# Attention results copied out of PSUM a whole bank at a time, sums transposed afterwards in SBUF

### What does this kernel compute?

```python
def attend(q, k, v, scale):
    ...
        s = jnp.einsum('bqhgd,bkhd->bhgqk', qblk, kf)
        p = jax.nn.softmax(s, axis=-1)
        return jnp.einsum('bhgqk,bkhd->bqhgd', p, vf)
    ...

def diff_attention(q, k, v, p, lam_init):
    ...
    o1 = attend(q[..., 0, :], k[..., 0, :], v, scale)
    o2 = attend(q[..., 1, :], k[..., 1, :], v, scale)
    o = rmsnorm(o1 - lam * o2, p['diff_subln_g']) * (1.0 - lam_init)

def token_mixers(h, p, lam_init, ctx, angs):
    ...
    o_ssm, hT_re, hT_im = ssm_mixer(u, h0_re, h0_im, p)
    ...
    mixed = jnp.concatenate([o_diff, o_gqa, o_ssm, o_mla], axis=-1).astype(h.dtype)
    return mixed @ p['w_out'], own + (hT_re, hT_im)
```

### What was edited?

A bank of a unit is now copied out by one 128x512 instruction instead of a 64x512 transposition and a 64x512 copy. The first bank goes to `Ob`, the second to `Db`. A new piece of VectorE work (`cs`) then transposes the sums' halves in place in SBUF, the reciprocals read from both buffers, and `rt` first copies the second output from `Db` to `Ob`. The last two units (`ON_ACT`) stay as they were. The planner gets the new pieces and lengths, so all the orders of the stage can differ.

```diff
-        put(("ce", u), "dve", 1.4, pre, 0)
-        put(("co", u), "dve", 1.4, [("ce", u)], 0)
+        whole = u not in ON_ACT
+        put(("ce", u), "dve", 0.7 if whole else 1.4, pre, 0)
+        put(("co", u), "dve", 0.7 if whole else 1.4, [("ce", u)], 0)
...
-            put(("rr", u), "dve", 0.45, [("co", u)], 1)
-            put(("rt", u), "dve", 0.7, [("rr", u)], 1)
+            put(("cs", u), "dve", 1.3, [("co", u)], 1)
+            put(("rr", u), "dve", 0.53, [("cs", u)], 1)
+            put(("rt", u), "dve", 1.1, [("rr", u)], 1)
...
             b = bank(obank(u, i))
+            if u not in ON_ACT:
+
+                dve.tensor_copy((Ob, Db)[i][u % 2], b).then_inc(*v_un.mark((l, u, i)))
+                return
             here, there = slice(64 * i, 64 * i + 64), slice(64 - 64 * i, 128 - 64 * i)
-            if u in ON_ACT:
-                dve.tensor_copy(Db[u % 2][here, :], b[there, :])
-            else:
-
-                dve.transpose(out=Db[u % 2][there, :], in_=b[there, :])
+            dve.tensor_copy(Db[u % 2][here, :], b[there, :])
             dve.tensor_copy(Ob[u % 2][here, :], b[here, :]).then_inc(*v_un.mark((l, u, i)))
+        elif op[0] == "cs":
...
+            dve.transpose(out=O[64:128, :], in_=O[64:128, :])
+            dve.transpose(out=S[0:64, :], in_=S[0:64, :]).then_inc(*v_un.mark((l, "cs", u)))
         elif op[0] == "rr":
...
-                dve.reciprocal(r16[u % 2][here, :], Db[u % 2][there, 0:512:32]).then_inc(*v_un.mark((l, "rr", u, i)))
+                dve.reciprocal(r16[u % 2][here, :], (Ob, Db)[i][u % 2][there, 0:512:32]).then_inc(*v_un.mark((l, "rr", u, i)))
         elif op[0] == "rt":
...
+            dve.tensor_copy(Ob[u % 2][64:128, :], Db[u % 2][64:128, :]).then_inc(*v_un.mark((l, "vo", u)))
+            for w in sDVE.new((v_un, (l, "vo", u))):
+                dve.wait_ge(*w)
             dve.transpose(out=Db[u % 2], in_=r16[u % 2].unsqueeze(2).to_broadcast([128, 16, 32])).then_inc(*v_un.mark((l, "rt", u)))
```

More of the change, by code:

```diff
@@ L1628, in dve_aux @@
             b = bank(obank(u, i))
+            if u not in ON_ACT:
+                dve.tensor_copy((Ob, Db)[i][u % 2], b).then_inc(*v_un.mark((l, u, i)))
+                return
             here, there = slice(64 * i, 64 * i + 64), slice(64 - 64 * i, 128 - 64 * i)
-            if u in ON_ACT:
-                dve.tensor_copy(Db[u % 2][here, :], b[there, :])
-            else:
-                dve.transpose(out=Db[u % 2][there, :], in_=b[there, :])
+            dve.tensor_copy(Db[u % 2][here, :], b[there, :])
             dve.tensor_copy(Ob[u % 2][here, :], b[here, :]).then_inc(*v_un.mark((l, u, i)))
+        elif op[0] == "cs":
+            u = op[1]
+            O, S = Ob[u % 2], Db[u % 2]
+            for w in sDVE.new((v_un, (l, u, 1))):
+                dve.wait_ge(*w)
+            dve.transpose(out=O[64:128, :], in_=O[64:128, :])
+            dve.transpose(out=S[0:64, :], in_=S[0:64, :]).then_inc(*v_un.mark((l, "cs", u)))
         elif op[0] == "rr":
             u = op[1]
-            for w in sDVE.new((v_un, (l, u, 1)), *([(v_un, (l, "rt", u - 2))] if u >= 2 else [])):
+            for w in sDVE.new((v_un, (l, "cs", u)), *([(v_un, (l, "rt", u - 2))] if u >= 2 else [])):
                 dve.wait_ge(*w)
```

### Where does the old version spend its time?

One profiled execution on the slowest core, in us unless ns is written; L12 is line 12 of the kernel. 1 busy time (PEld: TensorE's weight loads), 2 busy tenths in 40 slices (PEclk: granted clock), 3 DMA queues, 4 the chain that ended last, 5 costly groups with the idle time before them and its releaser, 6 DMA issues.

```text
span 1912.5 us, 25490 instructions; the slowest of 8 cores (1895.1 to 1912.5 us)
## 1 busy us (share of the span) xinstructions
PE 1588.8 (83%) x7766; PEld 714.5 (37%) x7766; DVE 1069.2 (56%) x1965; ACT 880.4 (46%) x1263; POOL 510.9 (27%) x658
## 2 busy tenths in 40 slices
PE   1668668776887999999998777887788999999995
PEld 0343224333233344444443322334332444444442
DVE  6663658994453666565335257699734473242334
ACT  3635468776682432111124466787777431202123
POOL 4255505775111002232310310377710100000000
PEclk9878789998998999999999888899999999999997
DMA  9854614445427152323232840534531502223203
GB/s 172 224 143 115 81 37 85 106 88 84 102 66 147 36 111 45 67 48 86 67 87 105 178 92 0 113 82 91 86 90 45 118 15 45 55 45 78 45 1 132
DMA packets 91108, 163.14 MB, mean 85 GB/s; under 512 B 36336, under 2 KB 55408, under 8 KB 84704
## 3 DMA queue, kind: packets, MB, share of 16 engines
q0 software_dynamic: 37616, 76.11, 25.0%
q1 hardware_dynamic: 53360, 85.40, 13.8%
HBM read 195.55 MB, written 42.01 MB: 124 GB/s over the span
## 4 chain that ended last, share of the span: by engine, by line
PE 55%; DVE 17%; issue 9%; DMA 7%; POOL 5%; ACT 5%; SPq 0%; DVEq 0%; ACTq 0%; POOLq 0%
PE pp L1938 17%; PE pp L1914 16%; PE pp L1488 5%; PE pp L1509 4%; DMA Ur<-wada 4%; PE pp L1892 3%; DVE Qr L817 2%; PE pp L1597 2%; PE pp L1235 2%; DVE Xr L1698 2%; DVE Xr L1635 1%; DVE Xr L1619 1%; PE pp L633 1%; ACT Nr L627 1%; DVE Qr L1401 1%
## 5 line engine op out<-in xcount | busy, mean ns | idle before, releaser
L1522 ACT ACTIVATE Xr<-pp 128x1024 bf16<-128x1024 f32 x416 | 411.2, 1023 | 144.4 <-PE pp L1488 137.8
L1914 PE MATMUL pp<-Hr,Vr 128*128 128x512 bf16 x1536 | 341.5, 383 | 0.0
L1938 PE MATMUL pp<-Kr,Vr 128*128 128x512 bf16 x1536 | 338.0, 382 | 0.0
L1924 ACT ACTIVATE Vr<-pp 128x512 bf16<-128x512 f32 x192 | 114.3, 597 | 442.2 <-PE pp L1914 429.9
L1509 PE MATMUL pp<-Xr,Vr 128*128 128x512 bf16 (+1 forms) x896 | 262.2, 374 | 47.1 <-DVE Xr L1635 47.1
L1488 PE MATMUL pp<-Qr,Kr 128*128 128x512 bf16 (+1 forms) x896 | 258.2, 377 | 31.0 <-DVE Qr L1401 15.8
L1947 DVE SCALAR_TENSOR_TENSOR Xr<-pp,mod_sb,Xr 128x512 f32<-128x512 f32 x192 | 143.1, 750 | 161.7 <-PE pp L1938 160.8
L1914 PEld LDWEIGHTS pp<-Hr,Vr 128*128 128x128 bf16 x1536 | 151.1, 99 | 182.7 <-issue 6.0
L1938 PEld LDWEIGHTS pp<-Kr,Vr 128*128 128x128 bf16 x1536 | 150.8, 98 | 182.4 <-issue 4.7
L1930 DVE TENSOR_TENSOR Kr<-Vr 128x512 bf16<-128x512 bf16 x192 | 90.1, 477 | 192.9 <-ACT Vr L1924 192.8
L1235 PE MATMUL pp<-Hr,Xr 128*128 128x512 bf16 x480 | 130.7, 425 | 21.2 <-DVE Xr L1361 10.7
(11 more groups left out here) (215 smaller groups left out, 2036.8 us busy)
## 6 DMA issues: line engine op xcount, KB each, us to landing
Vr<-w POOLq DMA_DIRECT2D x32, 1024.0 KB, 10.4
Ur<-wada POOLq DMA_DIRECT2D x80, 256.0 KB, 4.2
Xr<-xT SPq DMA_DIRECT2D x6, 2048.0 KB, 13.7
Xr<-prm_dr SPq DMA_DIRECT2D x16, 512.0 KB, 4.3
Xr<-tab_dr SPq DMA_DIRECT2D x16, 384.0 KB, 5.0
xpark<-Xr SPq DMA_DIRECT2D x3, 2048.0 KB, 6.5
Xr<-xpark SPq DMA_DIRECT2D x3, 2048.0 KB, 10.3
yT<-Xr SPq DMA_DIRECT2D x3, 2048.0 KB, 6.3
```

The lines of the kernel that those rows point to most:

```text
L1522: act.activation(out=pT[i % 3], in_=PP[i % 2][:, :], func=AF.Exp, scale=UNITS[u][1]["sc"]).then_inc(*a_ex.mark((l, i)))
L1914: ins = pe.matmul(bank(b), lhsT=W1V[n % 4][:, c, m0:m0 + 128], rhs=Ht[:, c, g * 512:(g + 1) * 512], start=(c == 0), stop=(c == 7))
L1924: act.activation(out=rl[n % 4], in_=bank(PBANK["w1", l, q, g, j]), func=AF.Relu).then_inc(*a_rl.mark((l, q, g, j)))
L1938: ins = pe.matmul(bank(b), lhsT=W2V[2 + j // 4][:, j % 4, f * 128:(f + 1) * 128], rhs=aT[:, j, g * 512:(g + 1) * 512], start=(j == 0), sto ...
```

### What were the times without the change?

| | before |
|---|---|
| time, median of 3 (lowest to highest) | 1918.27 us (1912.52 to 1922.95) |
| profiled execution, time and span | 1912.5 us |
| PE / DVE / ACT / POOL busy | 83% / 56% / 46% / 27% |
| chain that ended last: PE / DVE / issue / DMA | 55% / 17% / 9% / 7% |
| of it by line: DMA Ur<-wada; DVE L1635 (copy out of a bank) | 4%; 1% |
| attention stages (first to last value matmul's slices) | about 280 to 580 us and 1200 to 1497 us |

### Did it help?

Change in run time: +0.28%.

The changed kernel takes 1923.41 us (median of 21 runs) beside 1917.45 us for the kernel before, measured beside it: ratio 1.0028, 95% interval 1.0015 to 1.0041. It is slower by about 5 us, where 9 us less had been forecast.

A forecast was written before the change was run, and what follows sets the result against it. No engine was taken as full: TensorE stands at unit changes until VectorE empties a bank. 1918 - 24 (banks) + 8 (VectorE's added work) + 7 (adaLN tiles) = 1909 us, 1893 to 1927 us in 8 of 10 cases.

The forecast's parts named there:

- VectorE's added work would give back 8 us: In the SSM phases, about 30 units add up to 21 us of VectorE work, only partly on the path; 8 us taken.
- waits for adaLN tiles 7 us: Some of the earlier progress was to end in waits for DMA of adaLN tiles, 4% of the chain; 7 us taken.
- 0.69 forecast: Copying a whole bank out of PSUM was to take about 0.69 us, as length goes by columns and not by partitions.
- the bound of 0.69 us for each of 44 units: The further 64x512 copy, within SBUF, was to add up to 0.69 us of VectorE work per unit.
- taking half of the 47.1 us as won: TensorE's waits for result banks: banks come free 0.71 and 1.42 us earlier; half the idle time won, about 24 us.
- 24 - 8 = 16 us: About 24 us won from banks freed earlier, less 8 us given back for VectorE's added work in the SSM phases.
- The strongest way to a slower kernel: VectorE sets the SSM phases and TensorE waits for newly placed adaLN tiles: about 1932 us; slower at all had chance 0.19.
- VectorE's full 21 us: In the SSM phases, added copies and later products hold up the scans and next units by their whole 21 us.

### Why was the prediction wrong?

It was forecast that TensorE's waits for result banks (47.1 us over both layers in the profile before) would fall and half of them be won, that VectorE's added work would give back 8 us and waits for adaLN tiles 7 us, for 1909 us. The kernel came out at 1923.41 us against 1917.45 us, 0.28% slower.

What held: a whole bank is copied in 0.68 us, as long as half a bank before (0.69 forecast). TensorE's wait for banks fell from 47.1 to 12.3 us, more than was counted on. VectorE's added work was 22.3 us, below the bound of 0.69 us for each of 44 units. The added copy of the second output is worth about 10 us of its 22.7 us of VectorE's time, where 8 us had been taken: without it the kernel took 0.9978 of before.

The step that failed is the one from TensorE's wait to the time: "taking half of the 47.1 us as won", as if the engines went on in the orders that they had. The change also planned the orders of the stage anew, and the sum has no term for that but the 7 us for adaLN tiles. The runs show the term: the old instructions put into the new orders took 1.0095 of before, 18 us more. Within these orders the new instructions bring 0.66% (13 us), not far from the 24 - 8 = 16 us forecast for them, and 18 - 13 is the 5 us measured. That closeness is in part luck, as the parts don't simply add. In the orders of before the new instructions cost 1.66% (32 us), though TensorE's wait for banks was down to 13.9 us there too; the SSM's end came 12 us later in each layer and attention's 13 to 16 us, and why is not shown.

**The main cause of the measured outcome is the place of the sums' work in VectorE's order.** In the SSM phases VectorE is busy 83 to 85% of the time. The sums' work got longer and was planned among the SSM scans, so that the two SBUF buffers behind the banks were held 9.0 us after a unit's last copy instead of 4.9 us, and the copy of the unit after next had to be planned behind that. At one unit of each layer ScalarE then stood still for 11 us, and that unit took 6.5 and 7.0 us longer than before. Three runs show that this place costs time:

- With the same instructions as the changed kernel and only the sums' three pieces ranked with the copies, the kernel took 0.9931 of before (interval 0.9908 to 0.9954) instead of 1.0028, though VectorE was as busy (1090.0 us against 1091.5 us).
- With the old instructions in the changed kernel's orders the same new ranks took 1.0095 to 0.9962.
- With the kernel before and only the rank of its sums' work changed, it took 0.9940 (0.9920 to 0.9961), though TensorE still waited 40.1 us for banks.

A new rank also moves other work in the plan; that all three runs go the same way speaks for the place itself. It costs the kernel before too, 0.60%, and the changed kernel 0.97%. With the sums early in both, the change makes a difference of 0.1%, not clear of the noise: there it is not slower, but the 9 us forecast are not seen either. In the changed kernel the SSM phases cost attention 9.8 and 8.4 us, and all but 1.5 and 0.9 us of it came back before the stages ended. How much of the loss goes through the buffers' hold, how much through the share of VectorE's time that a new plan gives the SSM, and how much through TensorE's clock, which was at its lower level for 29.8 and 27.4 us of these phases instead of 13.7 and 13.0 us, the runs don't separate.

The strongest way to a slower kernel had been put as VectorE's full 21 us plus adaLN tiles, at 1932 us, a figure that no sum leads to. Its first half points at the right engine. The waits for adaLN tiles were no new cost, and the 7 us taken for them did not come: on core 3, TensorE's wait for these tiles in the first layer's stage was 20.0 us before and 13.5 us after, in the second layer's 5.3 and 4.6 us.

### What carries over to other kernels?

A wait that the profile puts on one buffer is worth something only if the next buffer behind it comes free too: follow the result out of PSUM to the last reader of its SBUF copy before counting the wait as won. Where two streams of work share an engine that is 85% busy, the order in which it takes them can be worth more than the instructions (here 0.6 to 1.3% for the rank of one kind of work); give the work that holds a buffer the rank of the work that waits for the buffer, and test that change alone before changing the instructions. When a change also re-plans an order, run the 2 x 2 of instructions and orders.

### What did the runs show of the hardware?

The 64x512 copy within SBUF took 0.424 us in the median and up to 0.98 us. In the eight traces of the kernel after, 261 of the 352 such copies took 0.42 us and had 0.04 us of GpSimd arithmetic beside them on average; the other 91 took 0.89 us on average, with 0.67 us of it. So the extra copy took twice its undisturbed time where it met GpSimd's work, as it often did in the SSM phases: from 280 to 500 us its mean was 0.59 to 0.61 us. The Trainium skill, page "VectorE: DVE Perf Modes", section "Why PSUM operands drop a tier", says that a source in PSUM keeps an fp32 copy from the mode with two read ports; the trace agrees, with 0.69 us for 64x512 out of PSUM and 0.42 us for 64x512 within SBUF.

TensorE paid for the 11 us stand twice, with the idle time and with slower matmuls behind it. After the stand the granted clock was at the lower level (1.2 GHz; pairs of value matmuls started 1.66 us apart, later 0.87 us), until 380.6 us, as these windows of the kernel after show:

```profile
376.00:381.00 5.00, 4.76 (x20) 1.98 (x21) 4.96 (x13) 1.85 (x2) 4.65 (x9) 0.54 1.03 277
381.00:386.00 5.00, 4.97 (x32) 2.11 (x30) 2.98 (x8) 4.79 (x6) 3.82 (x7) 1.00 0.12 13
```
